# One block for routing and experts, and three order and shape edits in the long convolutions, of a hybrid encoder layer

### What is the reference?

```python
n = rmsnorm(h)
q, k, v, hy, g_a, g_h = split(n @ w_in)
a_out = window_attention(q, k, v, sink)          # banded, +-128
kf    = rfft(taps)                               # taps = (sin-MLP features @ wout) * decay, forward and backward
h_out = hyena(hy, kf)                            # twice: z = gate * (irfft(rfft(z) * kf) + skip * z)
h = h + (sigmoid(g_a) * (a_out @ w_attn_up) + sigmoid(g_h) * (h_out @ w_hyena_up)) @ w_out
t = rmsnorm(h)
g, idx = top_k(softmax(t @ w_router).T, cap)     # each of 16 experts picks its tokens
h = h.at[idx].add(g * ((silu(t[idx] @ w_gate) * (t[idx] @ w_up)) @ w_down))   # w_*: 16 x (1024 x 2048)
y = rmsnorm(h)[meta tokens dropped]
```

### What was edited?

Four edits. (1) `stage_route` and `stage_experts` return their five instruction streams, and one block runs them after each other: the clear of semaphores and the barrier between them are gone. The seventh chunk of expert weights, once loaded by the routing, is loaded by the experts, whose loads now wait for the first gather of tokens; and in the routing the first two low-half subtractions of DVE come after a mark that GpSimd sets when it has issued this gather. The streams are otherwise the same, only indented differently; those lines are left out. (2) The second product of `hgen` (features by the low half of `wout`) had 64 contraction rows and gets 128: the low half's upper 64 rows are set to zero once. (3) In `PLACE`, `decay`, `hsum` and `hhi` move ahead by 0.15 to 0.2 of a turn. (4) Two ACT casts of merge weights near the end of the convolutions move from behind `zhi` of the last turn (position 14.15) to behind `yhi` of the last but one (14.75).

```diff
-PLACE = {..., "decay": -2.5, "hsum": -2.15, "hhi": -2.05, ...
+PLACE = {..., "decay": -2.65, "hsum": -2.35, "hhi": -2.25, ...
...
-    wtaps_lo = sb("wout_lo", [FILT_HIDDEN, CT, 4 * P], F32R)
+    wtaps_lo = sb("wout_lo", [P, CT, 4 * P], F32R)
...
+            nc.gpsimd.memset(wtaps_lo[FILT_HIDDEN:P, :, :].bitcast(F32), 0.0).then_inc(w_pad, 1)
             for st in steps:
...
                     pe.wait_ge(f_lo, 1)
+                    pe.wait_ge(w_pad, 1)
...
                         nc.tensor.matmul(out, feat[:, t0:t0 + m], whi, start=True, stop=False)
-                        last = nc.tensor.matmul(out, feat[0:FILT_HIDDEN, t0:t0 + m], wlo, start=False, stop=True)
+                        last = nc.tensor.matmul(out, feat[:, t0:t0 + m], wlo, start=False, stop=True)
...
-                if st == ("zhi", len(TURNS) - 1):
+                if st == ("yhi", len(TURNS) - 2):
                     act.wait_ge(kmm, before[len(TURNS)])
                     for i in range(2):
                         act.wait_ge(g.up_w_in[i], 32 if i % 2 == 0 else 16)
                         act.activation(g.wu_hi[i][:, :, :], g.up_w[i][:, :, :], ACT.Copy).then_inc(g.wu_hi_done, 1)
...
# stage_route, sync
             for n in range(3, RING):
                 load_chunk(sp, g, n)
-            for n in range(RING, AHEAD):
-                sp.wait_ge(g.ew_lo_done, 2 * (n - RING + 1))
-                load_chunk(sp, g, n)
...
# stage_route, vector
+        dve.wait_ge(issued, 1)
             for u in range(2):
                 dve.wait_ge(g.ew_hi_done, u + 1)
                 nc.vector.tensor_tensor(g.ew_lo[u][:, :], ...
...
# stage_route, gpsimd
             nc.gpsimd.indirect_dma_start(g.xe[0:SLOTS, :], None, g.hnS[:, :], ...).then_inc(g.gath, 16)
+        nc.gpsimd.memset(g.issue_mark[0:1, :], 0.0).then_inc(issued, 1)
...
-AHEAD = RING + 1
+AHEAD = RING
...
# stage_experts, sync
+        sp.wait_ge(gath, 16)
             for n in range(AHEAD, E * CHUNKS):
...
-        stage_route(g)
-        g.sem.end_stage()
+        route = stage_route(g)
         sb.at = top
-        stage_experts(g)
+        experts = stage_experts(g)
+        with nc.Block() as block:
+            @block.sync
+            def _(sp):
+                route[0](sp)
+                experts[0](sp)
...
         g.sem.end_stage()
```

More of the change, by code:

```diff
@@ new lines, in sync, with load_sig, load @@
+    def sync(sp):
+        def load_sig(m):
+            if m >= 2:
+                sp.wait_ge(gd, 2 * (m - 1))
+            sp.dma_start(sig[m % 2][:, :, :], g.sigS.rearrange("(q m p) t -> m p q t", q=2, p=P)[m]).then_inc(sgs[m % 2], 16)
+        def load(i):
+            if i >= 2:
+                sp.wait_ge(trn, i - 1)
+                sp.wait_ge(hnd, i - 1)
+                sp.wait_ge(hst[i % 2], 16 * (i // 2))
+            for r0, src in pieces[i]:
+                sp.dma_start(h[i % 2][r0:r0 + src.shape[0], :], src).then_inc(hin[i % 2], 16)
+        for k in range(4):
+            sp.wait_ge(g.hy_store[k], 32)
+        for k in range(GROUP, KT):
+            sp.dma_start(up(k), g.upS[k * P:(k + 1) * P, :]).then_inc(up_in, 16)
+        load_up_weights(sp, g, 3)
+        load_sig(0)
+        load_sig(1)
+        for i in range(4, NW):
+            sp.wait_ge(upd, 4 * (i - 3))
+            load_up_weights(sp, g, i)
+            if i == 4:
+                sp.wait_ge(u_lo, KT + 1)
+                for k in range(KT):
+                    sp.dma_start(raw[:, k, :], io["w_out"][0, k * P:(k + 1) * P, :]).then_inc(g.w_out_in[k], 16)
+            if i == 5:
+                load_sig(2)
+                load_sig(3)
+        for m in range(4, KT):
+            load_sig(m)
+        sp.wait_ge(upd, 4 * NW)
+        load(0)
+        load(1)
+        sp.dma_start(gain[:, :], io["norm_ffn_g"][0].partition_broadcast(P)).then_inc(cin, 16)
+        sp.wait_ge(gd, 2 * KT)
+        sp.dma_start(wr[:, :, :], io["w_router"][0].rearrange("(t p) e -> p t e", p=P)).then_inc(cin, 16)
+        for k in range(KT):
+            sp.dma_start(gcol[:, k:k + 1], io["norm_ffn_g"][0, k * P:(k + 1) * P].rearrange("(p a) -> p a", a=1)).then_inc(cin, 16)
+        for n in range(3):
+            load_chunk(sp, g, n)
+        for i, (t0, m) in enumerate(TOK_TILES):
+            sp.wait_ge(h2d, 2 * i + 2)
+            sp.dma_start(g.accS[t0:t0 + m, :], h[i % 2][0:m, :]).then_inc(hst[i % 2], 16)
+            sp.wait_ge(hnd, i + 1)
+            sp.dma_start(g.hnS[t0:t0 + m, :], hn[i % 2][0:m, :]).then_inc(st[i % 2], 16)
+            if i + 2 < NTOK:
+                load(i + 2)
+        sp.wait_ge(prod, 2 * NTOK)
+        for n in range(3, RING):
+            load_chunk(sp, g, n)
+        for k in range(2):
+            sp.wait_ge(st[k], 16 * ((NTOK + 1 - k) // 2))
+            sp.wait_ge(hst[k], 16 * ((NTOK + 1 - k) // 2))
@@ new lines, in scalar, with weights, rows, out_weights @@
+    def scalar(act):
+        def weights(i):
+            act.wait_ge(g.up_w_in[i % 4], (32 if i % 2 == 0 else 16) * (i // 4 + 1))
+            if i >= 2:
+                act.wait_ge(upd, 4 * (i - 1))
+            act.activation(whi[i % 2][:, :, :], g.up_w[i % 4][:, :, :], ACT.Copy).then_inc(wh, 1)
+        def rows(k):
+            for c in row_parts(k):
+                act.activation(uhi[:, k, c], up(k)[:, c], ACT.Copy).then_inc(u_hi, 1)
+        def out_weights(k):
+            act.wait_ge(g.w_out_in[k], 16)
+            act.activation(ohi[:, k, :], raw[:, k, :], ACT.Copy).then_inc(o_hi, 1)
+        act.wait_ge(g.up_attn_in, 16 * GROUP)
+        for k in range(GROUP):
+            rows(k)
+        act.wait_ge(up_in, 16 * (KT - GROUP))
+        for k in range(GROUP, KT):
+            rows(k)
+        for m in range(KT):
+            i = m + 2
+            if m % 2 == 0 and i < NW:
+                weights(i)
+            for b in range(2):
+                if m % 2 == 1 and b == 1 and i < NW:
+                    weights(i)
+                act.wait_ge(summed, 2 * m + b + 1)
+                act.activation(mhi[:, m, b * HALF:(b + 1) * HALF], banks[(2 * m + b) % 4][1][:, 0:HALF], ACT.Copy).then_inc(m_hi, 1)
+                if 2 <= m < 6:
+                    out_weights(2 * (m - 2) + b)
+        for i, (t0, m) in enumerate(TOK_TILES):
+            if i >= 2:
+                act.wait_ge(st[i % 2], 16 * (i // 2))
+            for b in range(2):
+                act.wait_ge(h2d, 2 * i + b + 1)
+                act.activation(hn[i % 2][0:m, b * BANK:(b + 1) * BANK], h[i % 2][0:m, b * BANK:(b + 1) * BANK], ACT.Square,
+                               accum_out=ss[0:m, b, i:i + 1]).then_inc(sq, 1)
+            act.wait_ge(mean, i + 1)
+            act.activation(rs[0:m, i:i + 1], ss[0:m, 2, i:i + 1], ACT.Sqrt).then_inc(root, 1)
+            act.wait_ge(trn, i + 1)
+            if i:
+                act.wait_ge(lmm, i)
+            act.activation(hT[:, 0:4, 0:m], g.ps[4][:, :].rearrange("p (k t) -> p k t", k=4)[:, :, 0:m], ACT.Copy).then_inc(t_act, 1)
+        act.wait_ge(own, NTOK + 4)
+        act.activation(lg[:, :, :], lg[:, :, :], ACT.Exp).then_inc(exd, 1)
+        act.wait_ge(aft, 1)
+        act.activation(af[0][ROWS[1], 0:PART], g.ps[7][ROWS[1], PART:2 * PART], ACT.Copy).then_inc(af_act, 1)
+        act.activation(af[0][ROWS[1], PART:WIDE], g.ps[6][ROWS[1], 0:WIDE - PART], ACT.Copy).then_inc(af_act, 1)
+        for u in range(4):
+            act.wait_ge(g.ring_in[u // 2], 16)
+            act.activation(g.ew_hi[u][:, :], g.ring[u // 2][:, u % 2 * HC:(u % 2 + 1) * HC], ACT.Copy).then_inc(g.ew_hi_done, 1)
@@ new lines, in gpsimd @@
+    def gpsimd(pool):
+        for i in range(2, NW):
+            pool.wait_ge(wh, i + 1)
+            nc.gpsimd.tensor_tensor(wlo[i % 4][:, :, :], g.up_w[i % 4][:, :, :], whi[i % 2][:, :, :].bitcast(F32), ALU.subtract)\
+              .then_inc(wl, 1)
+            if i >= 4:
+                for k in (2 * (i - 4), 2 * (i - 4) + 1):
+                    pool.wait_ge(o_hi, k + 1)
+                    nc.gpsimd.tensor_tensor(olo[:, k, :], raw[:, k, :], ohi[:, k, :].bitcast(F32), ALU.subtract).then_inc(o_lo, 1)
+        pool.wait_ge(slots, 2)
+        pool.wait_ge(trn, NTOK)
+        pool.wait_ge(hnd, NTOK)
+        for k in range(2):
+            pool.wait_ge(st[k], 16 * ((NTOK + 1 - k) // 2))
+            pool.wait_ge(hst[k], 16 * ((NTOK + 1 - k) // 2))
+        nc.gpsimd.indirect_dma_start(g.xe[0:SLOTS, :], None, g.hnS[:, :], bass.IndirectOffsetOnAxis(ap=g.slot_tok[0:SLOTS, 0:1], axis=0))\
+          .then_inc(g.gath, 16)
+        nc.gpsimd.memset(g.issue_mark[0:1, :], 0.0).then_inc(issued, 1)
@@ new lines, in tensor, with product, turn, logits @@
+    def tensor(pe):
+        def product(i, b):
+            t0, m = TOK_TILES[i]
+            if i < 2 and b == 0:
+                pe.wait_ge(m_lo, 2 * KT - 3 + i)
+            if i >= 2:
+                pe.wait_ge(h2d, 2 * (i - 2) + b + 1)
+            for k in range(KT):
+                if i == 0 and b == 0:
+                    pe.wait_ge(o_lo, k + 1)
```

(253 more changed lines are left out.)

789 lines of the change are left out of this document (211 added, 578 removed).

### Where does the old version spend its time?

The page is one execution under the profiler, slowest core; times in us unless marked ns, Lnnn a source line. Parts: engine busy times, 40 slices in busy tenths (PEclk is TensorE's granted clock), DMA queues, the critical chain, the costliest instruction groups (busy, mean ns, idle before and its releaser), DMA issues.

```text
span 1982.9 us, 25130 instructions
## 1 busy us (share of the span) xinstructions
PE 1855.6 (94%) x9286; PEld 1445.9 (73%) x9286; DVE 1409.5 (71%) x1447; ACT 1202.1 (61%) x1340; POOL 318.1 (16%) x220
## 2 busy tenths in 40 slices
PE   5999999969998899659999999999999999999996
PEld 5989777847888898447777777777777777777774
DVE  5664211127666442469999999999999999999997
ACT  4225665634444331337777777777777777777776
POOL 1224111125552340010000000001001100010010
PEclk8999999969999999879999999999999999999998
DMA  6332121146011746469999999999999999999995
GB/s 191 106 85 82 54 87 66 40 123 169 27 51 48 261 145 220 151 208 370 365 377 382 380 376 374 392 379 369 379 383 379 373 385 377 374 375 389 379 353 191
DMA packets 240392, 506.51 MB, mean 255 GB/s; under 512 B 22081, under 2 KB 56745, under 8 KB 240264
## 3 DMA queue, kind: packets, MB, share of 16 engines
q1 hardware_dynamic: 229640, 484.64, 67.7%
q0 software_dynamic: 10688, 21.03, 4.4%
HBM read 474.64 MB, written 31.41 MB: 255 GB/s over the span
## 4 chain that ended last, share of the span: by engine, by line
PE 54%; DVE 1%; issue 0%; ACT 0%; POOL 0%; POOLq 0%; DVEq 0%; ACTq 0%
PE bank L245 18%; PE bank L244 17%; PE bank L246 17%; PE bank L2074 2%; DVE we_lo L2207 1%; DVE w_ring L2272 0%; ACT we_hi L2132 0%; POOL out L2065 0%; DVE w_ring L2288 0%; ACT L2148 0%; DVE expert_out L2272 0%; DVE w_ring L2293 0%; ACT w_ring L2192 0%; DVE gate_silu L2225 0%; ACT gate_sigmoid L2148 0%
## 5 line engine op out<-in xcount | busy, mean ns | idle before, releaser
L2207 DVE TENSOR_TENSOR we_lo<-w_ring,we_hi 128x2048 fp32r<-128x2048 f32 x382 | 864.9, 2288 | 73.5 <-ACT we_hi L2132 68.8
L2132 ACT ACTIVATE we_hi<-w_ring 128x2048 fp32r<-128x2048 f32 x380 | 724.6, 1915 | 98.0 <-PE bank L246 97.9
L244 PE MATMUL bank<-we_hi,gathered_turned_hi 128*100 128x512 f32 x1024 | 405.4, 396 | 1.4 <-DVE gathered_turned_lo L2211 1.4
L245 PE MATMUL bank<-we_lo,gathered_turned_hi 128*100 128x512 f32 x1024 | 404.2, 395 | 0.0
L246 PE MATMUL bank<-we_hi,gathered_turned_lo 128*100 128x512 f32 x1024 | 402.2, 393 | 0.0
L246 PEld LDWEIGHTS bank<-we_hi,gathered_turned_lo 128*100 128x100 f32 x1024 | 168.7, 165 | 67.8
L244 PEld LDWEIGHTS bank<-we_hi,gathered_turned_hi 128*100 128x100 f32 x1024 | 168.8, 165 | 67.6 <-issue 1.7
L245 PEld LDWEIGHTS bank<-we_lo,gathered_turned_hi 128*100 128x100 f32 x1024 | 168.6, 165 | 64.5
L244 PE MATMUL bank<-normed_hi,w_hi 128*128 128x400 f32 x544 | 199.4, 366 | 11.4 <-ACT gate_sig L635 6.9
L244 PE MATMUL bank<-we_hi,hidden_turned_hi 128*100 128x512 f32 x512 | 204.0, 398 | 0.0
L245 PE MATMUL bank<-we_lo,hidden_turned_hi 128*100 128x512 f32 x512 | 201.3, 393 | 0.0
(11 more groups left out here) (310 smaller groups left out, 2581.5 us busy)
## 6 DMA issues: line engine op xcount, KB each, us to landing
w_ring<-in_w_exp_gate SPq DMA_DIRECT2D x64, 2048.0 KB, 15.3
w_ring<-in_w_exp_up SPq DMA_DIRECT2D x64, 2048.0 KB, 14.7
w_ring<-in_w_exp_down SPq DMA_DIRECT2D x64, 2048.0 KB, 16.3
w_raw<-in_w_in SPq DMA_DIRECT2D x68, 256.0 KB, 4.1
gate_rows<-gate_sig SPq DMA_DIRECT2D x16, 400.0 KB, 2.5
sig_pair<-gate_rows SPq DMA_DIRECT2D x8, 800.0 KB, 5.9
hy_conv_rows<-u_conv SPq DMA_DIRECT2D x12, 400.5 KB, 3.3
w_out<-in_w_out SPq DMA_DIRECT2D x8, 512.0 KB, 8.7
```

Of the source, the lines that this page charges most:

```text
L244: nc.tensor.matmul(out, whi, xhi, start=first, stop=False)
L245: nc.tensor.matmul(out, whi, xlo, start=False, stop=False)
L2132: act.activation(whi[(2 * k + half) % 4][:, :], ring[k % RING][:, half * HC:(half + 1) * HC], ACT.Copy).then_inc(w_hi, 1)
L2207: nc.vector.tensor_tensor(wlo[u][:, :], ring[k % RING][:, half * HC:(half + 1) * HC], whi[u][:, :].bitcast(F32), ALU.subtract).then_inc(w_ ...
```

### How long did it take before?

| | |
|---|---|
| time, median of 3 | 1986.47 us (1981.39 to 1986.96) |
| profiled execution: time, span | 1984.68 us, 1982.9 us |
| PE busy (matmul) | 1855.6 us, 94% of the span |
| DVE, ACT, POOL busy | 1409.5 us (71%), 1202.1 us (61%), 318.1 us (16%) |
| chain that ended last, share of the span on PE | 54% |
| one low-half subtraction of the experts on DVE (128x2048) | 2288 ns mean, 382 of them |

### Faster or slower?

Faster: a run takes 1.8% less time than it did.

The kernel after takes 1948.78 us (1946.68 to 1949.61), beside 1984.03 us before in the same comparison: a ratio of 0.982, 95% interval 0.98 to 0.9841, so 35 us less where 20.5 were forecast. The profiled execution after took 1949.56 us with a span of 1947.8 us.

A forecast was written before the change was run, and what follows sets the result against it. The prediction held that PE, or waits in front of it, paces both changed places. It summed 7 + 4.5 + 6 + 4 - 1 = 20.5 us of gain, so 1966 us, with a range of 1953 to 1977.

The forecast's parts named there:

- All four places where it expected a gain: Passage to the experts 7 us, end of the convolutions 4.5, row-count changes 6, earlier decay steps 4.
- the row count of the low taps product: Taps products of the convolutions: ending changes between 64 and 128 rows was counted as 6 us gained.
- the prediction's 13 us on PE: Taps products: 144 row changes of about 0.09 us, 13 us less those next to transposes.
- PE has other waits: Taps products: reason given for counting only 6 of the 13 us from row changes.
- The decay steps placed ahead: Convolutions: earlier decay steps should return about 4 of 7.4 us that PE waits for a bank.
- the one wait row that was shown: Convolutions: PE waits 7.4 us for a DVE decay that frees a bank.
- the strongest case on the other side: Convolutions: earlier decays make DVE wait for taps products before steps PE needs; 27 us more, 1997 us; slower 0.03.
- the 1.7 us a turn: Convolutions: DVE's feared wait for taps products in each of 16 turns, 27 us more in all.
- The passage to the experts: Between routing and experts: without the barrier, transposes start once the gather has landed; 7 of 9.4 us taken.
- DVE's two subtractions: Passage to the experts: 2.29 us of subtractions come behind the gather's issue, before those the first product needs; a cost.
- The end of the convolutions: ACT's 3.63 us wait for weights holds up a ready spectrum, PE idles 4.30 us; moving the casts returns about 4.5.
- The zeroing on GpSimd: Start of the convolutions stage: costs at most about 1 us.

### Why was the prediction right about the sign and too small?

The kernel became faster by 35 us; 20.5 were forecast, and 1948.78 us lies below the range given (1953 to 1977). All four places where it expected a gain gave one, three of them by the mechanism that it named; the terms were mis-sized, and the three largest errors lie in the same direction.

The main cause of the measured outcome is the row count of the low taps product. Full rows alone, put into the kernel before, made it 11 to 12 us faster (1972.66 beside 1984.33), and taken out of the kernel after they cost 13 us. The prediction had 6 us for it, and this is the step that failed first. It priced a change between 64 and 128 rows at 0.09 us, read from products of nine columns of weights that started 0.21 us apart instead of 0.12. Of the 144 products here 96 have 128 columns, and after a 64-row product of that width the next start comes 0.31 us later: over the 144 products the steps fell from 41.9 to 20.9 us, 0.146 us for each change. So the prediction's 13 us on PE were 21. That it then halved its 13 us because "PE has other waits" was the smaller error: with full rows alone the steps fell by 20.4 us, of which 14.1 reached the end of the convolutions' body and 11 to 12 the time of the kernel. What was held back had two places: with full rows alone PE's waits for the decays grew from 12.0 to 16.7 us, and its waits at the stage's start, for the low halves of the first taps, from 0.8 to 4.6 (to 9.6 with all edits).

That the cost is in the change and not in the 64 rows was shown by issuing the same four products, two with the high and two with the low half of the weights, as high, high, low, low instead of in turn: with half the changes in such a step it took 0.76 us instead of 1.15, and the kernel 6 to 8 us less. The Trainium skill says this of the array's modes, on the page "TensorEngine Tiling (Array Packing)", section "Key Properties": a change of tiling mode, not of the tile alone, drains TensorE. The traces agree with that in so far as the weight load behind a change starts together with its own product, 0.21 or 0.31 us after the product before it, where it otherwise starts 0.12 us ahead of its own; that TensorE is drained, no run here shows by itself. The page gives no price; the 0.146 us are this case's.

The decay steps placed ahead were forecast at 4 us, more than half of the 7.4 us of the one wait row that was shown. There were 12.0 us of such waits in four rows (7.4, 2.9, 0.9 and 0.8), all but 1.0 us of them vanished, and the places were worth 7 us taken out of the kernel after and 8 to 9 us put into the kernel before alone. The step that failed is the reading of one row as the whole wait. That earlier decays would make DVE stall and slow the kernel, the strongest case on the other side, did not happen in the body of the stage, where PE was busy for all 40 us of two stretches; the 1.7 us a turn at which it was priced stand in no row. At the stage's start the earlier places do cost a little: the first product of the taps' spectrum comes 10.1 to 10.6 us after the first taps product in three kernels that have them, and 8.1 to 8.8 in three that do not.

The passage to the experts was forecast at 7 of 9.4 us and gave 9.3. That the size was nearly right was luck, for the reason was not. The prediction took the gather to have landed when its record on GpSimd ended, so that the barrier alone held PE for 9.4 us, and charged DVE's two subtractions, now behind the gather's issue, as a cost. But in the kernel before the gather landed only 8.35 us after that record's end, and PE started 1.06 us later, which is the most that the barrier alone can have cost with the loads as they stood. Two other things made the landing late. One is DVE beside the issue: keeping DVE still made the issue 1.09 us instead of 5.04, and with DVE's wait for the issue taken out the transposes came 4.06 us later and the kernel took some 4 us more. The other is most likely the 2 MB load of the seventh chunk of expert weights, which the kernel before issued ahead of the landing and the kernel after behind it: the landing then took 4.0 us after the record's end instead of 8.35. No run moved that load alone, so its share, some 4.2 us, is read from traces and not shown.

The end of the convolutions was forecast at 4.5 us and gave 3.5. The idle PE before the product that the casts had held up fell from 4.30 to 0.46 us, and the products behind it took 0.29 us instead of 0.43, as the granted clock was 1.00 there instead of 0.50. But the stage's last products now take 0.43 us at a granted clock of 0.50, where they took 0.29 at 1.00, and give that back; what is left is the wait, 3.84 us, less some 0.4. The zeroing on GpSimd, forecast to cost up to 1 us, cost nothing that shows: it took 1.80 us and was done 4 us before the first taps product, which waited for another operand and starts 0.2 us earlier than in the kernel before.

With both edits the body of the convolutions, from the first taps product to the last, is 24.1 us shorter in the traces: 14.1 with full rows alone, 9.8 with the moved places alone. Taken out of the kernel after one by one they make 13 and 7 us of its time, each known to some 5 us on either side (both intervals taken together), so the times agree with that division but do not fix it.

### What carries over to other kernels?

Where a short contraction stands among full ones on TensorE, look at whether its weight load still runs under the product before it; zero rows that bring it to the full height, or an order that groups the short products, remove the change, and the price should be read from products of the width that is common, not from the first one met. A saving on PE does not reach the time whole, even where PE is busy 37.4 to 38.0 of 40 us: here it was 11 to 12 of 20.4 us. All waits on the same producer should be added up before one of them is priced. For a gather that GpSimd issues on the critical path, look at when it lands and not at when its record ends; it deserves a DVE that is idle for the microsecond of its issue, and probably no large load beside it.

### What did the runs show of the hardware?

Changing from 128 to 64 contraction rows and back on TensorE cost 0.09 to 0.20 us a change in the steps shown here and 0.146 on average, while products of 73, 80, 81 and 96 rows (the rest rows of the taps and spectra) follow full ones at the usual 0.12 to 0.13 us.

An indirect DMA issued by GpSimd took 5.04 us beside two DVE subtractions with both operands in SBUF and 1.09 us without them. In both kernels with the overlap its record ended 0.96 us after the second subtraction did (853.79 against 852.83, and 827.41 against 826.45), as if it had waited for them to end. The Trainium skill tells of something near on the page "SBUF — State Buffer", section "SBUF: two separate sides": while DVE runs an operation in a mode that uses two ports, GpSimd is locked out of the port pair that they share and cannot write the descriptors, so that the DMA seems blocked by the DVE instruction. An operation with two SBUF inputs, as the subtractions here, takes the pair by that section only against a GpSimd operation that reads SBUF. The two durations look like such a lock; which port was held, if any, no run here shows.

The other way round, a subtraction of DVE (128x256) took 4.18 us beside six GpSimd operations in a row and 0.41 us just before; it ended 0.29 us after the last of them.
